# A hybrid decoder layer: eight PSUM banks dealt out as three, two and three instead of four, two and two

### What does this kernel compute?

```python
x = x + 0.5 * swiglu(rmsnorm(x, g1), w_gate1, w_up1, w_down1)       # 1024 -> 2816 -> 1024
h = rmsnorm(x, gm)
q, k, v, zg = split(h @ w_in + b_in)                                # 512, 128, 128, 1024
y_attn = sliding_window_sink_attention(q, k, v, sinks)              # 8 heads, 2 for keys, window 128
u, vv = split(gelu(zg))
y_gmlp = u * (causal(w_s) @ layernorm(vv) + b_s)                    # in chunks of 128 positions
x = x + concat(rmsnorm(y_attn), rmsnorm(y_gmlp)) @ w_out + b_out
x = x + 0.5 * swiglu(rmsnorm(x, g2), w_gate2, w_up2, w_down2)
out = rmsnorm(x, gf)
```

### What was edited?

One bank goes from `psf` to the turning banks of `psm`. The pair of the scores becomes banks 3 and 4, and the turning banks are 5, 6 and 7. No step, order or size of work is changed.

```diff
-    psf = [... psum_tensor(f"psf{i}", [128, 512], F32) ... for i in range(4)]
+    psf = [... psum_tensor(f"psf{i}", [128, 512], F32) ... for i in range(3)]
...
-    psm += [... psum_tensor(f"psm{i}", [128, 512], F32) ... for i in (2, 3)]
+    psm += [... psum_tensor(f"psm{i}", [128, 512], F32) ... for i in (2, 3, 4)]
...
-            BANK[key] = psf[bank] if bank < 4 else psm[bank - 4]
+            BANK[key] = psf[bank] if bank < 3 else psm[bank - 3]
...
         def next_f(key):
             turn["f"] += 1
-            return take(turn["f"] % 4, key)
+            return take(turn["f"] % 3, key)
...
         def next_m(key):
             turn["m"] += 1
-            if 6 + turn["m"] % 2 in open_norm.values():
+            if 5 + turn["m"] % 3 in open_norm.values():
                 turn["m"] += 1
-            return take(6 + turn["m"] % 2, key)
+            return take(5 + turn["m"] % 3, key)
...
         def scores(step):
...
+            take(3, ("s", n, half))
             take(4, ("s", n, half))
-            take(5, ("s", n, half))
...
+            free[3] = (d_sc, NO[step])
             free[4] = (d_sc, NO[step])
-            free[5] = (d_sc, NO[step])
```

More of the change, by code:

```diff
@@ L244, in build_program @@
     lrs_sb = sb("lrs_sb", [128, 4], F32)
-    psf = [es.enter_context(nc.psum_tensor(f"psf{i}", [128, 512], F32)) for i in range(4)]
+    psf = [es.enter_context(nc.psum_tensor(f"psf{i}", [128, 512], F32)) for i in range(3)]
     ps_s = es.enter_context(nc.psum_tensor("ps_s", [128, 2, 512], F32))
     psm = [ps_s[:, 0, :], ps_s[:, 1, :]]
-    psm += [es.enter_context(nc.psum_tensor(f"psm{i}", [128, 512], F32))[:, :] for i in (2, 3)]
+    psm += [es.enter_context(nc.psum_tensor(f"psm{i}", [128, 512], F32))[:, :] for i in (2, 3, 4)]
     s4 = ps_s.rearrange("p g (h k) -> p (g h) k", h=2)
```

### What did one profiled run look like?

One profiled execution on the slowest core, in us unless ns is written; L12 is line 12 of the kernel. 1 busy time (PEld: TensorE's weight loads), 2 busy tenths in 40 slices (PEclk: granted clock), 3 DMA queues, 4 the chain that ended last, 5 costly groups with the idle time before them and its releaser, 6 DMA issues.

```text
span 1315.5 us, 17629 instructions; the slowest of 8 cores (1300.0 to 1315.5 us)
## 1 busy us (share of the span) xinstructions
PE 1200.6 (91%) x6316; PEld 589.3 (45%) x6408; DVE 523.8 (40%) x931; ACT 415.9 (32%) x568; POOL 191.8 (15%) x220
## 2 busy tenths in 40 slices
PE   5769999999899899998999997999998999989985
PEld 1336656655444344444444443444443444434444
DVE  2312232235335633366543367334655411321235
ACT  3411001122345421555223653225562122112213
POOL 0000100000011430114300115201241000000000
PEclk9879999999999999999999999999998999989988
DMA  7156934433366335744254743547342444644533
GB/s 161 43 91 136 180 55 75 71 67 54 63 94 101 67 54 91 115 79 78 50 90 67 124 74 67 82 78 114 65 83 38 71 74 77 108 86 70 102 72 129
DMA packets 37123, 111.54 MB, mean 85 GB/s; under 512 B 4016, under 2 KB 10672, under 8 KB 37040
## 3 DMA queue, kind: packets, MB, share of 16 engines
q0 software_dynamic: 24080, 92.65, 42.7%
q1 hardware_dynamic: 11728, 17.21, 4.2%
q10 hardware_dynamic: 1232, 0.56, 0.2%
HBM read 194.65 MB, written 8.39 MB: 154 GB/s over the span
## 4 chain that ended last, share of the span: by engine, by line
PE 72%; DVE 7%; ACT 6%; issue 6%; DMA 5%; POOL 3%; DVEq 0%; ACTq 0%; SPq 0%; POOLq 0%
PE psf L578 20%; PE psf L554 19%; PE psf L558 17%; PE psm L750 4%; PE psm L604 2%; PE psm L661 2%; PE psm L684 2%; DMA outT<-yr_sb 2%; DMA wm_sb<-win 2%; POOL pn_sb L470 1%; DVE hm_sb L919 1%; ACT L817 1%; PE psm L673 1%; DVE yr_sb L919 1%; DVE den_sb L1007 1%
## 5 line engine op out<-in xcount | busy, mean ns | idle before, releaser
L554 PE MATMUL psf<-h_sb,wf_sb 128*128 128x512 bf16 (+1 forms) x1546 | 349.7, 365 | 23.3 <-DMA wf_sb<-wup 13.2
L558 PE MATMUL psf<-h_sb,wf_sb 128*128 128x512 bf16 (+1 forms) x1571 | 347.6, 364 | 0.8
L578 PE MATMUL psf<-a_sb,wf_sb 128*128 128x512 bf16 (+2 forms) x1582 | 320.6, 360 | 14.2 <-DVE x_sb L939 6.9
L930 DVE TENSOR_TENSOR a_sb<-silu_sb,psf 128x512 bf16<-128x512 bf16 (+1 forms) x198 | 127.1, 642 | 467.0 <-PE psf L558 356.4
L554 PEld LDWEIGHTS psf<-h_sb,wf_sb 128*128 128x128 bf16 x1584 | 153.2, 98 | 184.5 <-issue 38.4
L578 PEld LDWEIGHTS psf<-a_sb,wf_sb 128*128 128x128 bf16 x1606 | 158.4, 99 | 167.9 <-issue 29.5
L817 ACT ACTIVATE silu_sb<-psf 128x512 bf16<-128x512 f32 (+1 forms) x198 | 111.0, 561 | 372.9 <-PE psf L554 372.4
L558 PEld LDWEIGHTS psf<-h_sb,wf_sb 128*128 128x128 bf16 x1584 | 156.0, 99 | 161.3 <-issue 4.2
L939 DVE SCALAR_TENSOR_TENSOR x_sb<-psf,x_sb 128x512 f32<-128x512 f32 (+1 forms) x152 | 90.6, 603 | 168.6 <-PE psf L578 164.7
L461 POOL DMA_DIRECT2D wf_sb<-wup x88 | 47.4, 540 | 550.7 <-PE psf L558 367.5
L817 ACT ACT_TABLE_LOAD x39 | 50.0, 1283 | 130.0 <-PE psf L554 129.6
(11 more groups left out here) (83 smaller groups left out, 748.3 us busy)
## 6 DMA issues: line engine op xcount, KB each, us to landing
wf_sb<-wup POOLq DMA_DIRECT2D x88, 512.0 KB, 5.7
wf_sb<-wdn POOLq DMA_DIRECT2D x31, 704.0 KB, 7.1
wm_sb<-win POOLq DMA_DIRECT2D x28, 512.0 KB, 6.6
wm_sb<-wout POOLq DMA_DIRECT2D x16, 512.0 KB, 6.0
outT<-yr_sb SPq DMA_DIRECT2D x24, 256.0 KB, 3.3
x_sb<-xT SPq DMA_DIRECT2D x2, 2048.0 KB, 20.6
x_sb<-xT SPq DMA_DIRECT2D x2, 1536.0 KB, 8.3
outT<-yr_sb SPq DMA_DIRECT2D x16, 128.0 KB, 2.0
```

The lines of the kernel that those rows point to most:

```text
L554: m = pe.h.matmul(pg[:, 0:n], w[:, 0, d, :], h_sb[:, d, c0:c0 + n], start=d == 0, stop=d == 7)
L558: m = pe.h.matmul(pu[:, 0:n], w[:, 1, d, :], h_sb[:, d, c0:c0 + n], start=d == 0, stop=d == 7)
L578: m = pe.h.matmul(po[:, 0:n], w[:, l, k * 128:(k + 1) * 128], a_sb[:, l, c0:c0 + n], start=l == 0, stop=l == 10)
L930: dve.h.tensor_tensor(a_sb[:, lf % 11, c0:c0 + n], silu_sb[:, g % 2, 0:n], BANK["up", g][:, 0:n], ALU.mult).then_inc(d_a, 1)
```

### How long did it take before?

| | |
|---|---|
| time, median of 3 runs (lowest to highest) | 1315.78 us (1310.24 to 1316.28) |
| the profiled execution: its time / span of its slowest core | 1317.16 us / 1315.5 us |
| spans of the eight cores | 1300.0 to 1315.5 us |
| TensorE matmuls busy | 1200.6 us, 91% |
| VectorE busy | 523.8 us, 40% |
| ScalarE busy | 415.9 us, 32% |
| GpSimd busy | 191.8 us, 15% |
| granted TensorE clock of the slowest core | 0.975 of full speed |
| the chain that ended last, by engine | TensorE 72%, VectorE 7%, ScalarE 6%, issue 6%, DMA 5%, GpSimd 3% |

### Did it help?

Slower: a run takes 0.56% more time than it did.

With three feed-forward banks and three turning banks for the mixer the kernel took 1322.57 us (median of 15 runs, from 1317.55 up; before 1315.78 us over as many): 1.0056 times the time before, with a 95% interval of 1.0035 to 1.0077. (Comparisons leave out executions in which one die ran slow.) The profiled execution took 1317.70 us.

A forecast was written before the change was run, and what follows sets the result against it. The prediction took TensorE, busy 91% of the span, to bound the kernel. Losses of 2.6 + 1.3 + 2 + 2 less a gain of 3 made it about 5 us slower, 1320 us, 8 in 10 between 1311 and 1333.

The forecast's parts named there:

- slower by over half a per cent: Whole kernel: the forecast's case of a time over 0.5% longer than before, chance 0.40.
- no change: Whole kernel: the forecast's case of a time within 0.5% of before, chance 0.52.
- The end of pass 0: A norm holds VectorE 5.38 us, three evictions follow; two groups of lead cover 3.8 us: about 1 us lost at each of two norms.
- The last pass: Where norms hold VectorE, down groups already waiting in two places lose one group's lead each: 2.6 and, at 256 columns, 1.3 us.
- The mixer, where 2 us were allowed for late silus: Mixer, where projections and table loads hold ScalarE longer: 2 us lost in all.
- the silu that the forecast called just in time: Mixer: a late silu ends at 403.53 us; the up group that would want its bank starts at 403.77 us.
- its strongest case against itself: Mixer work hides late silus and evictions, data waits absorb end-of-pass losses, the mixer's 4.3 us come off whole: 1311 us.
- The gain: Mixer groups' waits for an eviction, 2.6 us before a norm's sum and 1.7 us before the weighted values: 3 us taken back.

### Why was the prediction right, and where its terms were off?

The kernel became slower by 0.56% (0.35 to 0.77%), 1322.6 us against 1315.8; 1320 us had been forecast, with a range of 1311 to 1333 us, and slower by over half a per cent as the second likeliest case (0.40) behind no change (0.52). The main cause is the one named: with three banks, a feed-forward group must wait for its bank wherever VectorE is held up between feed-forward groups, in passes 0 and 3, outside the mixer: the down groups' waits for evictions alone went from 6.0 to 11.7 us. Giving the fourth bank back to these passes alone, with three and three left in the mixer, brought these waits to 5.9 us and the kernel to 1310.5 us, 0.9968 of before (0.9947 to 0.9989). With three banks for the feed-forward groups throughout and the bank that they lost left idle, instead of given to the mixer, it took 1328.8 us, 1.0096 of before.

The terms one by one; a stretch is the time between two marked matmuls, and lengths and waits are means over the eight cores in one execution each.

- The end of pass 0, put at 1 us at each of two norms, was sized right: two waits of 1.2 us, and the stretch from the first down group to the mixer's first projection went from 200.6 to 203.4 us, within 0.1 us on every core. The reason holds too: with a norm's eight rows cut into two steps of four, three banks needed 200.6 us again.
- The last pass, put at one group's lead in each of two places (2.6 and 1.3 us): its long stretch, from the mixer's end to the last up group, grew by 1.9 us. In the tail behind it the down groups' wait for evictions grew from 2.0 to 4.4 us where 1.3 had been allowed, and the stretch by 1.6 us, since the waits for the last up group's bank and for weights happened to be shorter in this execution (1.8 us, 2.7 before). The mechanism was the one stated, but these sizes are not one group's lead alone: the norm in front of the evictions is itself as long as the output stores make it, and that varies.
- The start of pass 0 was left out of the sum. There the first groups wait 0.7 us for a silu, which comes late behind a table load of 1.28 us, and 1.7 us for a product, held up behind a norm's eight rows of 384 columns in one step of 4.32 us. Neither wait was there before. The stretch up to the first down group grew by 1.2 us, less than the waits; those for weights and for the norm's rows were shorter, 19.1 us after 19.7. This is the step that was missing.
- The mixer, where 2 us were allowed for late silus, had none of it: not one gate or up group waited for a bank there, and the silu that the forecast called just in time caused no wait. The forecast had this as its strongest case against itself: other mixer work stands between the groups and lengthens the lead. That this is the reason was not tested.
- The gain, put at 3 us of the 4.3 us of bank waits in the mixer: both waits, 2.6 and 1.7 us, vanished, and the mixer's long stretch, from its first to its last output projection, shortened by 2.4 us. About 0.7 us went into a longer wait for the norm's squares, and the granted clock of this stretch was 0.986, 0.990 before; how much the clock took is not shown. With three and three banks in the mixer alone, at 0.989, 3.8 us came off it. The stretch from the mixer's first projection to its first output projection grew by 0.8 us, which is not shown to be the banks' doing: it varies by 1 to 2 us between the cores of one execution.

So the mechanism and the places were right in the main, but that the sum came so close is partly luck: two errors about offset each other, a start that was forgotten and a mixer loss that did not come. The sum of the stretches is 6.0 us, where 5 us had been forecast. The timed difference of the slowest cores, 6.8 us with an interval of 4.6 to 10.1 us, agrees with either.

The Trainium skill, in Perfetto Trace Analysis, section Matmuls, has independent matmul groups rotate through PSUM banks so that the emptying of one overlaps the matmuls of the next. The traces agree with it: where the ring ran out of banks at the end of pass 0, TensorE stood 1.2 us for an eviction, and with one bank more it did not stop.

How many banks the rotation needs is seen at the end of pass 0. There 32 matmuls took 5.36 us, so a down group of 11 takes 1.84 us. VectorE's step of 5.38 us held up the eviction of a group that ended, by an estimate from these rows, at 296.4 us (two groups before TensorE stood still at 300.1 us), and TensorE had the bank again at 301.3 us. These 4.9 us are longer than two groups, 3.7 us, which is the lead of three banks, and shorter than three, 5.5 us, which is the lead of four.

### What carries over to other kernels?

The depth that a ring of banks needs was set here by the longest single hold of the engine that empties it, not by the mean time of an emptying. Count the work that lies in front of an eviction in that engine's queue, the stores it waits for among it, and compare it with the matmul groups in the ring less one. Where stages differ, let the ring differ by stage: the same eight banks dealt as four and two outside the mixer and three and three within were 0.3% faster than before (0.1 to 0.5%), while either deal held throughout gave away a part. Or shorten the hold: with the norm's rows in two steps the kernel took 1308.4 us with three and three banks, and 1305.9 us with four and two (one run each).

### What did the runs show of the hardware that had not been expected?

A wait can cost more than its length, since the granted clock can fall behind it. In the tail of the kernel after, on core 5, TensorE stood 4.16 us for an eviction, and the granted clock (the column after the busy times) of the 4.5 us that followed was 0.62, then 1.00 again:

```profile
1290.20:1294.70 4.50, 4.41 (x26) 3.36 (x27) 1.03 (x3) 0.72 (x2) 0.00 (x0) 0.62 0.29 110
1294.70:1299.00 4.30, 4.30 (x42) 3.87 (x40) 1.50 (x4) 0.07 (x1) 0.00 (x0) 1.00 0.00 0
```

Its matmuls there, from the timeline:

```profile
1290.29 1.82 PE L578 MATMUL psf<-a_sb,wf_sb 128*128 128x256 bf16 x11 [4.16 <-DVE x_sb L939]
...
1292.33 2.40 PE L578 MATMUL psf<-a_sb,wf_sb 128*128 128x256 bf16 x11
...
1294.68 1.36 PE L578 MATMUL psf<-a_sb,wf_sb 128*128 128x256 bf16 x11
```

Most of that stretch ran at the lower of the clock's two levels, 1.2 GHz, and two groups took 1.82 and 2.40 us instead of 1.36 us: 1.5 us on top of the wait. Before, on the same core, a wait of 1.84 us at this place was followed by 1.00 and groups of 1.36 us. But the length of the wait alone does not settle it. Before, on core 4, a wait of 1.96 us here was followed by 0.57 (first line); after, on core 7, one of 3.26 us was followed by 1.00 (second line):

```profile
1287.40:1291.40 4.00, 4.00 (x22) 2.96 (x23) 1.23 (x4) 0.33 (x1) 0.00 (x0) 0.57 0.36 111
...
1285.10:1289.50 4.40, 4.38 (x41) 3.95 (x42) 1.57 (x5) 0.72 (x2) 0.00 (x0) 1.00 0.27 101
```

Over the whole tail the mean granted clock of the cores was 0.956 before and 0.945 after; with a norm's eight rows cut into two steps of four, it was 0.980 with four and two banks and 0.952 with three and three.

The Trainium skill, in Perfetto Trace Analysis, section Matmul Optimizations, says that TensorE scales its power with its use, so that matmuls should run back to back in batches. The rows above show the clock and not the power, and agree with the advice: an eviction that comes late can be paid for twice, here with 4.16 us of waiting and 1.5 us of slower matmuls.
